# Recurrent gates as 64-row blocks in the four corners of the array, running maximum by row tiles, and three reordered waits in a two-layer streaming encoder

### What does this kernel compute?

```python
# A: RG-LRU; u is the causal conv of a_x, 512 channels
xb = x.reshape(B, S, LRU_HEADS, LRU_BLOCK)                     # 8 heads of 64
gates = jnp.einsum('bshi,ghij->gbshj', xb, w_rg).reshape(2, B, S, W) + b_rg[:, None, None, :]
r, i = sigmoid(gates[0]), sigmoid(gates[1])
log_a = -LRU_C * r * softplus(-lam)
h = scan(a = exp(log_a), u = sqrt(-expm1(2*log_a)) * (i * x))  # h_t = a_t h_{t-1} + u_t
# C: mLSTM, a running maximum over time stabilises the exponents
m_t = jnp.maximum(jnp.max(Dlog, axis=-1), inter_log)
sc = jnp.exp(Dlog - m_t[..., None]) * jnp.einsum('bhctd,bhcsd->bhcts', qh, kh)
# B: sliding-window attention: values of two 64-frame chunks are read together
out = jnp.einsum('bkgcqj,bcjkd->bcqkgd', probs, vc)
```

### What does the change do?

- The gates' weights lie as 64 x 64 blocks (`w_gates`) rather than in zero-padded 128 x 128 matrices. Gate 0 multiplies each head's block in its own diagonal corner of the array, and gate 1 in the off-diagonal corners, from a copy of the conv output with its partition halves swapped (`u_other`), made by two DMAs on the GpSimd queue once the conv is done. The gates move from ahead of `group(6)` to between its two chunks.
- The running maximum's rows are copied by ScalarE to partitions 32, 64 and 96, three copies, and the four products use one 32-row tile each and write one bank each (4 to 7); the last waits on the transposes that write bank 7.
- ScalarE casts the paired chunk (`AT_IN + 16`) ahead of the gates' sigmoids rather than after the tanh.
- The wait on `bC_made` moves from ahead of the values' transposes (step 0) to ahead of the scores (step 1).

```diff
@@ constants
-        c[h, K_SEL + P * h:K_SEL + P * (h + 1)] = 1.0
+        c[32 * h + h, K_SEL:K_SEL + P] = 1.0
@@ buffers
-        wbd = sb("wbd", [P, 2 * KW, P])
+        w_gates = sb("w_gates", [P, KW, P])
+        u_other = sb("u_other", [P, KW, T])
-        rows16 = sb("rows16", [16, 3, T])
-        rows, ifr = rows16[0:4], rows16[:, 0, :]
+        row_sets = sb("row_sets", [P, 3, T])
+        rows, ifr, ceilings = row_sets[0:4], row_sets[0:16, 0, :], row_sets[:, 1, :]
@@ GpSimd, load_layer
-                    a = 64 * par
-                    pool.dma_start(
-                        wbd[a:a + 64, :, a:a + 64],
-                        w_rg[l].rearrange("g (m q) i j -> q i (g m) j", q=2)[par]).then_inc(lay_in, 16)
+                    for g in range(2):
+                        a = 64 * (par ^ g)
+                        pool.dma_start(
+                            w_gates[a:a + 64, :, 64 * par:64 * par + 64],
+                            w_rg[l].rearrange("g (m q) i j -> q g i m j", q=2)[par, g]).then_inc(lay_in, 16)
@@ GpSimd, start and main loop
-            link(nc.gpsimd.memset(wbd[:, :, :], 0.0))
                         if i == 0:
+                            pool.wait_ge(u_made, l + 1)
+                            for a in (0, 64):
+                                pool.dma_start(u_other[a:a + 64, :, :], s4(1)[64 - a:128 - a, :, :]).then_inc(other_in, 16)
                             pool.wait_ge(sc_made, l + 1)
@@ ScalarE
                 act.wait_ge(rows_made, l + 1)
+                for h in range(1, 4):
+                    nc.scalar.copy(ceilings[32 * h:32 * h + 4, :], ceilings[0:4, :]).then_inc(rows_spread, 1)
                 evac(l, s4(6), ACT.Identity, bias_col(C_Q), 2, cq_made)
+                his(base + AT_IN + 12 + RING + 1)
                 act.wait_ge(rg_done, l + 1)
@@ VectorE
-                    mt = ps[:, 5 + h // 2, 256 * (h % 2):256 * (h % 2) + 256]
+                    mt = ps[:, 4 + h, 256:512]
@@ TensorE, group
-                def group(g):
+                def group(g, between=None):
                     for kk in range(2):
+                        if kk == 1 and between is not None:
+                            between()
                         cm_chunk(base + AT_IN + 2 * g + kk, kk, bank, xh, xl, first=kk == 0, last=kk == 1)
@@ TensorE, gates and running maximum
-                pe.wait_ge(u_made, l + 1)
-                for g in range(2):
+                def gate_blocks():
+                    pe.wait_ge(u_made, l + 1)
+                    pe.wait_ge(other_in, 32 * (l + 1))
                     for m in range(KW):
-                        ins = mm(ps[:, 4 + 2 * g + m // 2, 256 * (m % 2):256 * (m % 2) + 256], wbd[:, KW * g + m, :],
-                                 s4(1)[:, m, :])
-                ins.then_inc(rg_done, 1)
-                group(6)
+                        cols = slice(256 * (m % 2), 256 * (m % 2) + 256)
+                        for g, inputs in enumerate((s4(1), u_other)):
+                            for par in range(2):
+                                a, b = 64 * par, 64 * (par ^ g)
+                                ins = mm(ps[a:a + 64, 4 + 2 * g + m // 2, cols], w_gates[b:b + 64, m, a:a + 64],
+                                         inputs[b:b + 64, m, :])
+                    ins.then_inc(rg_done, 1)
+
+                group(6, gate_blocks)
                 pe.wait_ge(rows_made, l + 1)
+                pe.wait_ge(rows_spread, 3 * (l + 1))
                 pe.wait_ge(gates_made, 2 * l + 2)
...
+                ins.then_inc(cols_T, 1)
                 for h in range(4):
-                    ins = mm(ps[:, 5 + h // 2, 256 * (h % 2):256 * (h % 2) + 256], kc[0:4, K_SEL + P * h:K_SEL + P * h + P],
-                             rows[:, 1, :])
+                    if h == 3:
+                        pe.wait_ge(cols_T, l + 1)
+                    ins = mm(ps[:, 4 + h, 256:512], kc[32 * h:32 * h + 4, K_SEL:K_SEL + P], ceilings[32 * h:32 * h + 4, :])
@@ TensorE, steps
                     if s == 1:
+                        pe.wait_ge(bC_made, l + 1)
                         pe.wait_ge(rope_made, l + 1)
...
                     if s == 0:
-                        pe.wait_ge(bC_made, l + 1)
                         for ch in range(NCH):
                             ins = nc.tensor.transpose(ps[:, 7, P * ch:P * ch + P], vT[:, L * ch:L * ch + P], ident)
```

More of the change, by code:

```diff
@@ L85 @@
 PCN = PC_B + 32
-K_ID, K_TRI, K_COS, K_SIN, K_SEL, K_ONE = 0, 128, 256, 512, 768, 1280
+K_ID, K_TRI, K_COS, K_SIN, K_SEL, K_ONE = 0, 128, 256, 512, 768, 896
 K_N = K_ONE + 256
@@ L310, in build @@
         rope_made = sem("rope_made")
+        other_in = sem("other_in")
+        rows_spread = sem("rows_spread")
+        cols_T = sem("cols_T")
         rot_in = sem("rot_in")
@@ L627, in _ @@
                 ffn(base + AT_FFN1, 2 * l * NFF)
-                act.wait_ge(lay_in, 96 * (l + 1))
+                act.wait_ge(lay_in, 128 * (l + 1))
                 nc.scalar.copy(wifs[:, :, 0:8], wif[:, :, :]).then_inc(wif_cast, 1)
@@ L1037, in _ @@
                 dve.wait_ge(if_done, l + 1)
-                dve.wait_ge(lay_in, 96 * (l + 1))
+                dve.wait_ge(lay_in, 128 * (l + 1))
                 ifc2 = ifc[:, :].rearrange("p (t x) -> p t x", t=TT)
@@ L1603, in _ @@
                     nc.tensor.transpose(ps[:, 7, 4 * t:4 * t + 4], rows[:, 0, P * t:P * t + P], ident[0:4, 0:4])
-                    nc.tensor.transpose(ps[:, 7, 8 + 4 * t:12 + 4 * t], rows[:, 2, P * t:P * t + P], ident[0:4, 0:4])
+                    ins = nc.tensor.transpose(ps[:, 7, 8 + 4 * t:12 + 4 * t], rows[:, 2, P * t:P * t + P], ident[0:4, 0:4])
+                ins.then_inc(cols_T, 1)
                 for h in range(4):
-                    ins = mm(ps[:, 5 + h // 2, 256 * (h % 2):256 * (h % 2) + 256], kc[0:4, K_SEL + P * h:K_SEL + P * h + P],
-                             rows[:, 1, :])
+                    if h == 3:
+                        pe.wait_ge(cols_T, l + 1)
+                    ins = mm(ps[:, 4 + h, 256:512], kc[32 * h:32 * h + 4, K_SEL:K_SEL + P], ceilings[32 * h:32 * h + 4, :])
                 ins.then_inc(rows_T, 1)
```

### What did one profiled run look like?

How to read it: one execution, slowest core, us unless ns; L and a number is a source line. 1 busy time by engine, 2 the same in 40 slices (tenths; PEclk the granted TensorE clock), 3 DMA queues, 4 the chain that set the end, 5 groups by cost and what they waited for, 6 DMA issues and landing times.

```text
span 1412.1 us, 21217 instructions
## 1 busy us (share of the span) xinstructions
PE 1396.7 (99%) x8846; PEld 1253.7 (89%) x8846; DVE 1089.3 (77%) x1405; ACT 688.7 (49%) x883; POOL 57.7 (4%) x108
## 2 busy tenths in 40 slices
PE   9999999999999999999999999999999999999996
PEld 8888889999999888888878888899999998888885
DVE  6666687899888976667976667868998889766687
ACT  5444445664546444444454444457545464444441
POOL 0500000000000110000000000000000001000000
PEclk9999999999999999999999999999999999999999
DMA  8775545546544586555566655554466447655541
GB/s 289 255 219 181 199 156 174 175 166 202 188 142 160 193 257 217 188 179 179 172 216 210 195 192 179 180 179 150 160 217 180 149 149 233 223 195 195 191 149 60
DMA packets 168432, 264.46 MB, mean 187 GB/s; under 512 B 9086, under 2 KB 101584, under 8 KB 168336
## 3 DMA queue, kind: packets, MB, share of 16 engines
q1 hardware_dynamic: 163616, 249.66, 53.5%
q0 software_dynamic: 4720, 13.44, 3.2%
HBM read 260.70 MB, written 1.05 MB: 185 GB/s over the span
## 4 chain that ended last, share of the span: by engine, by line
PE 93%; DVE 6%; DMA 0%; ACT 0%; issue 0%; DVEq 0%; SPq 0%
PE ps L1443 21%; PE ps L1301 18%; PE ps L1303 18%; PE ps L1302 18%; PE ps L1445 11%; PE ps L1338 4%; PE ps L1566 2%; DVE big L939 2%; DVE wlo L791 1%; PE ps L1410 1%; DVE wide L1232 0%; DVE S L1231 0%; DVE big L875 0%; DMA xtok<-in_x 0%; PE ps L1668 0%; PE ps L1528 0%
## 5 line engine op out<-in xcount | busy, mean ns | idle before, releaser
L791 DVE TENSOR_TENSOR wlo<-raw,whi 128x1024 fp32r<-128x1024 f32 x468 | 549.4, 1221 | 171.9 <-ACT whi L556 166.7
L556 ACT CAST whi<-raw 128x1024 fp32r<-128x1024 f32 x460 | 459.0, 1050 | 380.5 <-PE ps L1303 267.0
L1443 PE MATMUL ps<-xhl,whi 128*128 128x512 f32 x1280 | 446.2, 392 | 0.0
L1445 PE MATMUL ps<-xhl,wlo 128*128 128x256 f32 x1280 | 357.9, 280 | 0.0
L1301 PE MATMUL ps<-xhl,whi 128*128 128x256 f32 x1056 | 299.4, 284 | 0.0
L1302 PE MATMUL ps<-xhl,whi 128*128 128x256 f32 x1056 | 297.0, 281 | 0.0
L1303 PE MATMUL ps<-xhl,wlo 128*128 128x256 f32 x1056 | 296.9, 281 | 0.0
L1443 PEld LDWEIGHTS ps<-xhl,whi 128*128 128x128 f32 x1280 | 240.3, 188 | 52.9
L1445 PEld LDWEIGHTS ps<-xhl,wlo 128*128 128x128 f32 x1280 | 240.5, 188 | 1.4
L1301 PEld LDWEIGHTS ps<-xhl,whi 128*128 128x128 f32 x1056 | 199.7, 189 | 1.3 <-issue 1.0
L1302 PEld LDWEIGHTS ps<-xhl,whi 128*128 128x128 f32 x1056 | 199.8, 189 | 0.2
(11 more groups left out here) (242 smaller groups left out, 1407.4 us busy)
## 6 DMA issues: line engine op xcount, KB each, us to landing
raw<-in_ffn_w_in SPq DMA_DIRECT2D x172, 512.0 KB, 5.0
raw<-in_w_in SPq DMA_DIRECT2D x140, 512.0 KB, 4.5
raw<-in_ffn_w_out SPq DMA_DIRECT2D x88, 512.0 KB, 4.1
raw<-in_w_br SPq DMA_DIRECT2D x32, 512.0 KB, 5.0
raw<-in_w_out SPq DMA_DIRECT2D x16, 512.0 KB, 4.7
raw<-in_ple_gate_w SPq DMA_DIRECT2D x16, 512.0 KB, 4.5
gv<-in_ln_g POOLq DMA_DIRECT2D x8, 512.0 KB, 4.8
b_bc<-in_ln_b POOLq DMA_DIRECT2D x8, 512.0 KB, 6.3
```

Of the source, the lines that this page charges most:

```text
L556: nc.scalar.copy(whi[:, slot, half_], raw[:, source, half_]).then_inc(whi_half, 1)
L791: ins = nc.vector.tensor_tensor(low, source_, high.bitcast(F32), ALU.subtract)
L1443: nc.tensor.matmul(ps[:, 2 * q + u, :], w[:, k, u, P * q:P * q + P], xhl[:, :, 4 * kk + k, :], start=kk == 0 and k == 0, stop=False, skip_ ...
L1445: ins = nc.tensor.matmul(ps[:, 2 * q + u, 256:512], v[:, k, u, P * q:P * q + P], xh[:, 4 * kk + k, :], start=False, stop=kk == 1 and k == ...
```

### How long did it take before?

| what | value |
|---|---|
| time, median of 3 runs (lowest, highest) | 1414.01 us (1412.19, 1417.47) |
| the profiled execution: its own time, its span | 1413.93 us, 1412.1 us |
| PE / PEld / DVE / ACT busy | 1396.7 / 1253.7 / 1089.3 / 688.7 us |
| DMA mean rate | 187 GB/s |
| chain that ended last, by engine | PE 93%, DVE 6% |
| PE idle from 10 to 1380 us | 3.3 us (1370.00 less 1366.74 busy) |
| longest waits of PE | 1.4, 1.3 and 1.0 us |
| first recurrent gate product, layer 1 | starts at 267.7 us |
| first of the products for the running maximum, layer 1 | starts at 282.8 us |
| DMA share from 260 to 265 us, from 265 to 270 us | 0.00, 0.72 |

### What happened to the run time?

Change in run time: -0.49%.

| | before | after |
|---|---|---|
| median of 6 runs (lowest, highest), us | 1414.62 (1412.19, 1417.47) | 1408.01 (1407.43, 1408.56) |
| ratio, 95% interval | | 0.9951 (0.9939 to 0.9963) |
| span of the profiled execution, us | 1412.1 | 1406.3 |

The change takes 6.6 us off the median. The spread between executions falls from 5.3 to 1.1 us.

The account below looks back on a forecast made before the run. TensorE was taken to bound the kernel. Gains of 3.7 us (gates) and 2.4 us (running maximum), about 6 us, less some 0.3 for changes of shape, take 1414.0 us to 1408.3, within 1404.5 and 1413.5.

Parts of the forecast that it names:

- TensorE bounds the kernel, so only its own time counts: Whole change: TensorE is busy 1366.74 of 1370 us, so only its time removed or new waits reach the end.
- The gates would gain 3.7 us: Gates' products, both layers: all four array corners overlap, so 7.2 us become 3.5 us, 3.7 us less.
- The running maximum would gain 2.4 us: Running maximum's products, both layers: four row tiles cut 3.9 to 1.0 us, perhaps 1.5 with wait and drain; 2.4 less.
- The swapped copy and VectorE's exponents would be in time: Copy lands near 271.4 us, needed near 273; exponents ready at 290.2, asked for near 292; both fit by about 2 us.
- The cast and the values' transposes move waits that TensorE does not show, so nothing comes from them: ScalarE's earlier cast and the later wait on mixer C's output: no TensorE wait to remove, so no gain.

### Why was the prediction right and where it was wrong?

**The time and its size held.** 1408.3 us was forecast and 1408.01 us measured, ratio 0.9951 (0.9939 to 0.9963). The sum behind it was not made of the right terms throughout: two were too large, one was missing, and one step was wrong. That they met so closely is in part luck.

**TensorE bounds the kernel, so only its own time counts: held.** The changed kernel has the same waits of TensorE as before, none new, and its gain is in TensorE's two stages and its clock.

**The gates would gain 3.7 us: right mechanism, size 2.7 us.** Four corners run at once: but for the first, each set of four records starts 0.22 us after the last, as one full record did. Measured from the products ahead to those behind, a layer goes from 3.69 to 2.32 us. The time agrees: the changed kernel is 2.4 us below the kernel before with the row tiles alone. The missing 0.35 us a layer lie at the two changes of tile form, where the gap in starts is 0.21 us on entry against 0.12 us, and where the array empties on the way out; all changes of form together had been given 0.3 us. The Trainium skill, TensorEngine Tiling (Array Packing), Key Properties, says that changing the tiling mode drains TensorE, which agrees with these gaps.

**The running maximum would gain 2.4 us: 2.1 measured in its stage, 3.8 in the time.** With the row tiles alone put into the kernel before, it took 1410.39 us against 1414.15. The stage shrinks by 1.06 us a layer. The rest had no term in the sum: in the kernel before the granted clock falls to 0.5 (1.2 GHz) for about 3.4 us, worth 1.7 us, just behind four products that use 4 of the 128 rows, and in this kernel and the changed one no traced execution shows that. That the rest of the 3.8 us is such falls is likely, not shown: the traced execution of the kernel before has the fall in layer 1 and not in layer 2, and with the gates alone moved, the products on 4 rows as before, the trace has none in either layer. That the few rows are to blame is weaker still: with all 128 rows read, 124 of them zeros, and the same product time the median was 1.2 us lower and the spread 2.5 instead of 5.6 us, but the ratio's interval (0.9981 to 0.9999) barely excludes no effect.

**The swapped copy and VectorE's exponents would be in time: held, with more room.** The copy was estimated at 7.3 us from another DMA; it took 3.1 to 3.7 us, issued at 264.0 us for a need at 273.7. (From 263.1 us its 7.3 us would end at 270.4, not at the 271.4 that the forecast had.) The exponents were ready at 291.4 us, and TensorE asked for them at 294.0 rather than near 292, so the room was 2.6 us.

**"The cast and the values' transposes move waits that TensorE does not show, so nothing comes from them": wrong, and this is the step that failed.** The two moves are the cast of the paired chunk, now ahead of the gates' sigmoids on ScalarE, and the wait on mixer C's output, now at the scores instead of the values' transposes. The kernel before was read for waits that the moves could remove. But the change creates the waits, by bringing TensorE forward and the gates' results on ScalarE back, and the early cast is what prevents them. Without the two moves, the kernel with the row tiles alone shows no new wait of TensorE, that with the moved gates alone 2.4 us in all, and that with both 5.6 us. With both moves put back the changed kernel took 1416.65 us, with the cast put back alone 1415.67, with the transposes' wait put back alone 1409.24. So the early cast carries about 7.7 us, more than the whole change gains, and the wait about 1.2 us. The chain of the late cast: cast at 283.0 instead of 273.8 us, VectorE idle for 5.1 us and then late, a weights' DMA issued at 324.3 instead of 322.9 us, now behind the attention's rotary copies on GpSimd's queue, its chunk cast 4.6 us later, step 0's sigmoids 4.6 us later, TensorE stopped for 3.2 us and its clock down behind the stop. Two links stay open. That the copies ahead of it made the DMA so slow was not tested. And the chain explains the traced execution (1412.2 us), the fastest of twelve; the other 3.5 us up to the median were not traced.

**The main cause of the measured outcome** is that 2.43 us of TensorE time a layer is gone, 4.9 us of the 6.6, and that the early cast lets it reach the end: without it the kernel took 1415.67 us. The remaining 1.7 us went with the row tiles and are most likely falls of the clock. The time came out as forecast since the terms of the sum were 0.8 us too large (5.7 against 4.9), the missing 1.7 us more than made up for that, and the kernel before, taken at 1414.0 us, measured 1414.6 in six runs; and since the moves, although misread, were in the change.

### What carries over to other kernels?

When an instruction is moved later on the bounding engine, follow everything that waits for it on the other engines until their queues come back to the bounding one: a cast 9 us late cost TensorE nothing where it stood and stopped it 50 us further on, by way of a buffer freed late. Small moves in a change are not decoration; price them against the changed kernel, not against the old one. And where one engine is "busy" all the time, look at the granted clock in windows of 1 us, since a slow stretch shows in no list of waits.

### What did the runs show of the hardware that was not expected?

- Four corner products of 64 x 64 with two different streams of data into each row half ran as one: 0.22 us for four records of 256 columns.
- The clock fell to 1.2 GHz without any idle time of TensorE in the records, just behind 2 us of four-row products, for some 3.4 us. It did so in layer 1 of the kernel before, but not in its layer 2, and in neither layer with the gates alone moved.
- Behind a stop of 2.4 us the clock stood at 1.2 GHz for 3.4 and 6.8 us, behind one of 3.2 us for 3.4 us. Stops of 0.6 to 1.3 us at the same places had no fall behind them in the traces. At the change of layer, behind stops of 1.4 and 1.3 us, two of the eight traced executions have a fall of some 3.4 us and six have none.
- With the engines' DMA share at 0.7 and then 1.0, and with copies of another queue issued 0.8 us ahead, a chunk's cast started 9.8 us after its issue; with the chunk 0.7 us ahead of them it was 6.7 us, but with the chunk 1.9 us behind them, in the kernel with the row tiles alone, 7.2 us. The Trainium skill, Trainium Kernel Development and Optimization, Key Constraints, says that DMAs from the SP, ACT and POOL queues run on the same 16 engines and interleave; in this case the 160 KB rotary copies took 6.4 us from issue to landing (median) beside the weights, and the 256 KB swapped copies 3.4 us with the engines idle when they were issued, which agrees.
